# Announcing gate/up weights one expert later and loading down weights earlier in the expert stream of a hybrid decoder step

## The diff under test

SyncE's loop over the experts is reordered. Before, iteration x waits for the gate/up weights of expert x+1 and announces them, then waits for the down weights of x and announces them, and then issues the down load of x+1. After, iteration x announces the gate/up weights of x itself, issues the down load of x+1 as soon as the down weights of x-1 are copied, and only then waits for the down weights of x. So the down load of x+1 no longer waits for the landing of gate/up x+1 and of down x, and the announcement of gate/up x+1 now stands behind the landing of down x and the issue of gate/up x+3. The loads of xf and gate2 move from behind the loop into iteration NE - 3 = 29, ahead of the down load of expert 31.

```diff
-                sp.wait_ge(gu_loaded[3], 32)
-                sp.sem_inc(gu_here, 1)
                 for x in range(NE):
-                    if x + 1 < NE:
-                        sp.wait_ge(gu_loaded[x % 3], 32 * ((x + 3) // 3))
-                        sp.sem_inc(gu_here, 1)
-                    sp.wait_ge(dn_loaded[(x - 1) % 2 if x else 2], 16 * ((x + 1) // 2 if x else 1))
-                    sp.sem_inc(dn_here, 1)
+                    sp.wait_ge(gu_loaded[(x - 1) % 3 if x else 3], 32 * ((x + 2) // 3 if x else 1))
+                    sp.sem_inc(gu_here, 1)
                     if x >= 2 and x + 1 < NE:
                         e = expert_at(x + 1)
                         sp.wait_ge(down_copied, copied_down(x - 1))
                         load_down(x + 1, e)
+                    sp.wait_ge(dn_loaded[(x - 1) % 2 if x else 2], 16 * ((x + 1) // 2 if x else 1))
+                    sp.sem_inc(dn_here, 1)
                     if x == 0:
                         sp.wait_ge(vector_once, IDXS_READY)
                         sp.wait_ge(tensor_once, TOKS_MM)
...
                         load_gate_up(x + 3, e)
-                chunks = copied_gate_up(NE - 3)
-                sp.wait_ge(gate_copied, chunks)
-                sp.wait_ge(up_copied, chunks)
-                for t in range(2, NT):
-                    sp.dma_start(xf[t], xp1_d[t * P:(t + 1) * P, :]).then_inc(xf_loaded[t], 16)
-                sp.dma_start(gate2, mod_d[0:1, 5 * D:6 * D].to_broadcast([P, D])).then_inc(rows2n_loaded, 16)
-                sp.dma_start(xf[NT][0:DEC, :], xp1_d[SEQ:SEQ + DEC, :]).then_inc(xf_loaded[NT], 16)
+                    if x == NE - 3:
+                        chunks = copied_gate_up(x)
+                        sp.wait_ge(gate_copied, chunks)
+                        sp.wait_ge(up_copied, chunks)
+                        for t in range(2, NT):
+                            sp.dma_start(xf[t], xp1_d[t * P:(t + 1) * P, :]).then_inc(xf_loaded[t], 16)
+                        sp.dma_start(gate2, mod_d[0:1, 5 * D:6 * D].to_broadcast([P, D])).then_inc(rows2n_loaded, 16)
+                        sp.dma_start(xf[NT][0:DEC, :], xp1_d[SEQ:SEQ + DEC, :]).then_inc(xf_loaded[NT], 16)
```

## What the kernel has to compute

```python
def hmoe(v, w_rg, b_rg, w_re, b_re, w_gate, w_up, w_down):
    ...
    gate = jnp.take_along_axis(pg, g_sel[:, None], axis=1) * jax.nn.softmax(top_v, axis=-1)
    eid = (g_sel[:, None] * EXPERTS_PER_GROUP + top_i).reshape(-1).astype(jnp.int32)
    ...
    def expert_block(args):
        xb, e = args
        hb = jax.nn.silu(xb @ w_gate[e]) * (xb @ w_up[e])
        return hb @ w_down[e]
    ypad = lax.map(expert_block, (xpad.reshape(NB, MOE_BLOCK, D), blk_e)).reshape(P, D)
    ys = (ypad[dest] * gw_s[:, None]).astype(v.dtype)
    return jnp.zeros((T, D), v.dtype).at[tok_s].add(ys)
...
        xp = layer_norm(alpha * xp + mp[:, 5] * f[:n_p].reshape(xp.shape), ln2_g[l], ln2_b[l])
```

## Where the time went without the edit

| what | value |
|---|---|
| median of 3 runs | 1532.29 us (1528.99 to 1532.94) |
| the profiled execution's own time | 1532.29 us |
| its span in the trace | 1530.7 us |
| PE busy over the span | 1363.9 us (89%) |
| DVE busy over the span | 952.7 us (62%) |
| DMA bytes, mean rate | 365.87 MB, 239 GB/s |
| chain that ended last: PE, DMA | 28%, 21% of the span |
| of which `ring<-in_w_down_dram` | 18% |

### One profiled run, no edit

The page is one execution under the profiler, slowest core; times in us unless marked ns, Lnnn a source line. Parts: engine busy times, 40 slices in busy tenths (PEclk is TensorE's granted clock), DMA queues, the critical chain, the costliest instruction groups (busy, mean ns, idle before and its releaser), DMA issues.

```text
span 1530.7 us, 38250 instructions
## 1 busy us (share of the span) xinstructions
PE 1363.9 (89%) x13487; PEld 1007.7 (66%) x13487; DVE 952.7 (62%) x1702; ACT 572.6 (37%) x886; POOL 293.7 (19%) x325
## 2 busy tenths in 40 slices
PE   4799999999999999789999449998899899999954
PEld 3688989999888888578588435544455455555521
DVE  5755553968999988877677565443444353351639
ACT  3322331535655565732232103433343243241522
POOL 4000002211000000200000013333333343443400
PEclk9899999999999999899999769999999999999977
DMA  9666414644333435832232949999999998978684
GB/s 280 192 244 235 157 42 148 214 154 143 113 112 115 124 113 186 309 97 92 77 98 77 388 168 404 407 407 406 407 407 397 407 363 352 407 291 329 242 304 154
DMA packets 169586, 365.87 MB, mean 239 GB/s; under 512 B 16040, under 2 KB 94944, under 8 KB 166312
## 3 DMA queue, kind: packets, MB, share of 16 engines
q1 hardware_dynamic: 150616, 308.72, 55.2%
q0 software_dynamic: 18320, 54.08, 10.1%
q10 hardware_dynamic: 576, 2.10, 0.5%
HBM read 324.06 MB, written 45.63 MB: 242 GB/s over the span
## 4 chain that ended last, share of the span: by engine, by line
PE 28%; DMA 21%; DVE 6%; issue 2%; SPq 1%; DVEq 1%; ACT 0%; POOLq 0%; ACTq 0%
DMA ring<-in_w_down_dram 18%; PE PS L2071 10%; PE PS L2202 7%; PE PS L2220 4%; PE PS L2102 1%; PE PS L2137 1%; DMA ring<-in_w_up_dram 1%; PE PS L2190 1%; PE PS L2211 1%; DMA wo_raw<-in_w_out_dram 1%; DVE ring L2649 1%; DVE ring L2654 1%; PE PS L2094 1%; DVE ring L2663 1%; SPq L1678 1%
## 5 line engine op out<-in xcount | busy, mean ns | idle before, releaser
L939 PE MATMUL PS<-big 128*128 128x344 f32 x2592 | 425.9, 325 | 1.7 <-DVE big L1192 1.7
L939 PEld LDWEIGHTS PS<-big 128*128 128x128 f32 x2592 | 414.9, 191 | 10.4 <-issue 6.7
L2202 PE MATMUL PS<-ring,arena 128*32 128x256 f32 x5248 | 300.9, 381 | 0.5 <-DVE arena L2539 0.5
L2202 PEld LDWEIGHTS PS<-ring,arena 128*32 128x32 f32 x5248 | 162.1, 110 | 113.9 <-issue 14.6
L2220 PE MATMUL PS<-ring,arena 128*32 128x256 f32 x2624 | 166.7, 397 | 23.8 <-DVE arena L2547 23.8
L1835 POOL DMA_INDIRECT arena<-v_d,icur x84 | 103.3, 1230 | 285.6 <-DVE icur L2551 159.1
L2002 ACT ACTIVATE ring<-ring 128x1024 f32 x124 | 121.1, 1048 | 58.7 <-PE PS L2202 58.7
L2220 PEld LDWEIGHTS PS<-ring,arena 128*32 128x32 f32 x2624 | 79.1, 113 | 81.1 <-DVE arena L2547 25.6
L1843 POOL DMA_INDIRECT f_d<-arena,scur x82 | 103.2, 1259 | 66.7 <-issue 44.9
L2543 DVE SCALAR_TENSOR_TENSOR arena<-arena,PS 128x128 f32<-128x128 f32 x82 | 23.6, 288 | 140.2 <-ACT arena L1979 91.8
L2594 DVE COPY ring<-ring 128x4096 f32 x31 | 72.5, 2339 | 57.8 <-SPq L1712 44.7
(11 more groups left out here) (469 smaller groups left out, 1831.5 us busy)
## 6 DMA issues: line engine op xcount, KB each, us to landing
ring<-in_w_gate_dram SPq DMA_DIRECT2D x32, 2048.0 KB, 14.7
ring<-in_w_up_dram SPq DMA_DIRECT2D x32, 2048.0 KB, 20.3
ring<-in_w_down_dram SPq DMA_DIRECT2D x32, 2048.0 KB, 10.2
arena<-in_w_ada_dram SPq DMA_DIRECT2D x16, 1024.0 KB, 6.7
arena<-in_w_in_dram SPq DMA_DIRECT2D x20, 512.0 KB, 8.0
upper<-in_w_ada_dram SPq DMA_DIRECT2D x8, 1024.0 KB, 11.5
upper<-in_w_in_dram SPq DMA_DIRECT2D x16, 512.0 KB, 4.0
arena<-acs_d SPq DMA_DIRECT2D x8, 1024.0 KB, 4.8
```

What stands on the lines that cost most here:

```text
L939: mm = pe.matmul(PS[:, 3 * b + a, 0:CU], wss[b][:, i, k, :], us[:, j, k, a * CU:(a + 1) * CU], start=(k == 0 and (i, j) == PARTS[0]), stop ...
L2202: mm = pe.matmul(PS[32 * g:32 * g + 32, 3, 0:FH], xT[:, c, CAP * q:CAP * q + CAP], wcur[:, w:w + FH], start=(q == 0 and c == 0), stop=(q = ...
```

## Expected

The prediction took the weight stream (403 GB/s) to bound the experts' stage up to 1207 us and PE from 1258 to 1424. Its terms, 0 + 4.7 - 2, gave about +2.7 us: 1535 us, from 1528 to 1543.

## Measured

New time over old: 1.0121, so slower.

| | before | after |
|---|---|---|
| median of 4 runs each | 1531.28 us | 1549.34 us |
| ratio | | 1.0121, 95% interval 1.0102 to 1.0141 |
| the profiled execution's own time | 1532.29 us | 1546.65 us |
| its span in the trace | 1530.7 us | 1545.0 us |

The change made the kernel slower by 1.2%, about 18 us. In the two profiles the first gate/up product of the experts starts at 914.46 us (before) and 910.23 us (after), for reasons ahead of the code that changed; from there to the end it is 616.2 us before and 634.8 us after, so the two profiles hold the loss too, and all of it lies behind that point.

The account below looks back on a forecast made before the run.

Parts of the forecast that it names:

- such delays vanish in the wait for the next down weights, 0 us, at most a few: At expert 6, later up copies were to be absorbed while the next down copy idled 5.45 us: 0 us, at most a few.
- An earlier down load brings nothing: Experts' stage, up to 1207 us and 1258 to 1424: issuing a down load earlier was expected to gain nothing in either.
- The delay: At expert 6, VectorE's up-weight copy was to start about 3.4 us later, its announcement standing behind expert 8's up-load issue.
- The end: Seven loads ahead of down 31 were to make it land 4 to 5 us later, counted as 4.7 us.
- given back by the last scatter: At the end, the moved loads no longer compete with the last scatter, which may give back 2 us.
- The way to slower that the forecast named: Late announcements not hidden because PE has work left: three of 3.4 us on top, 1545 us; slower had chance 0.35.

## Looking back

### Why the prediction was wrong

The forecast was 1535 us, 2.7 us or 0.2% over the kernel before, and so no change; the measured time is 1549.34 us, 18 us over it. The main cause is the late announcement of the gate/up weights, that is, of SyncE's signal that lets ScalarE and VectorE copy a new expert's weights: with that alone made late in the kernel before, the time rose to 1549.98 us, and with it alone put back in the changed kernel, the time fell to 1533.74 us.

- **The step that failed: "such delays vanish in the wait for the next down weights, 0 us, at most a few".** The forecast read this wait at expert 6, in the part that the weight stream bounds, and carried the result over to all experts. From 1258 to 1424 us PE is busy for 165.71 of 166 us, so there is no such wait to vanish in. The forecast had seen this row, but took from it only that an earlier load gains nothing there, not what a later announcement costs there. Each group of a big and two small experts lost 5.1 to 5.5 us between 1240 and 1445 us, 16 us for three groups.

- **Up to 1207 us the step held roughly.** At expert 6 PE now waits 4.16 us for the gate copy, and the waits for down weights next to it, 1.89 and 3.48 us before, are gone. The loss up to 1240 us is 2.7 us, within the "at most a few".

- **"An earlier down load brings nothing" held.** The weight stream moved 403 GB/s up to 1207 us before and 405 after, and the order of the experts' loads is the same. The kernel with the early down load and the early xf loads but without the late announcement (1533.74 us) and the one with the xf loads alone moved (1534.32 us) agree within their intervals. The early down load alone was not tried; that it is neutral rests on this pair.

- **The delay was read at the wrong engine.** The forecast put it at 3.4 us, from VectorE's copy of expert 6's up weights; that copy came 3.7 us later, counted from the first gate/up product, so the figure was good for it. But ScalarE's copy of the gate weights is due first, and at expert 6 it came 8.7 us later. At the first of the three groups it starts 1.2 us after the previous down copy begins when the announcement is put back, and 5.5 us after with the late one. In between lie the rest of that down copy, for which SyncE now waits ahead of the announcement, and 2.9 us of SyncE's own work, from 1242.72 to 1245.63: three issues of 0.37 to 0.46 us and two rounds of register loads. In ScalarE's program the read-out of the previous unit stands behind the gate copy, so it came late as well, and PE stood for 3.8 us. With the announcement moved ahead of the register loads and the gate/up issues, these waits shrank to 1.5 us and the kernel took 1537.09 us.

- **PE's clock added to it.** After such a wait the gate/up product of 64 matmuls took 5.01 us instead of 3.66: the granted clock was 0.57 in the 4 us behind the wait. 3.8 us and the 1.35 us more for the product make 5.1 of the 5.1 to 5.5 us of a group. The forecast had no term for this.

- **The end was the one loss foreseen, and alone it was sized low.** Seven loads ahead of the last down load (six of xf, the rows for the last layer norm, and gate2) were put at 4.7 us, less 2 us given back by the last scatter, a figure for which the forecast named no row. With those loads alone moved, the last down copy came 7.2 us later, the last scatter took 2.12 instead of 5.37 us, and the time rose by 4.8 us. In the changed kernel this is hidden: the last units come later than the weights, and what is paid instead is the announcement of expert 30, held behind the issue of these loads (a wait of PE of 7.3 us).

- **The way to slower that the forecast named was this one, with a price of 10 us:** late announcements that are not hidden, because PE has work left, three times 3.4 us. It had the mechanism, and its number three matches the three groups, though it did not say where they lie; each delay was about 5.3 us, not 3.4.

The Trainium skill (page "DMA: Bandwidth & Descriptors", section "Issuing engines are not separate DMA queues") says that spreading DMAs over engines saves only the sequencer's time to start them, which is usually small beside the transfer. The issues at 1242.89 to 1245.63 us agree: each took 0.37 to 0.46 us, and a load of 2 MB takes about 5 us at 405 GB/s. Up to 1207 us the trace differs: there the issue at 982.51 us took 5.74 us, as long as a transfer. In both places the time stood ahead of a signal, not beside a transfer, and so on the critical path.

### What to carry to other kernels

An engine that both feeds a queue and announces what has landed should announce first: each issue and register load ahead of an announcement delays the consumer, and the price is read at the consumer that is due first: here that was ScalarE's gate copy and not VectorE's up copy. A delay that one stage absorbs in a wait is paid in a stage where the limiting engine never waits (5.1 to 5.5 us for 4.3 us of lateness here), so price a later signal stage by stage. "It waits for nothing" says that an earlier load gains nothing there; it also says that nothing there hides a delay.

### What the runs showed of the hardware

Behind PE's long waits its clock was low, and behind the short ones it was full. Four microseconds behind a wait of 3.8 us in the changed kernel (us, PE, PEld, DVE, ACT and POOL busy, granted clock, DMA share, GB/s):

```profile
1250.00:1254.00 4.00, 3.88 (x38) 1.92 (x42) 1.68 (x3) 0.62 (x3) 3.02 (x2) 0.57 1.03 423
```

The same behind a wait of 1.5 us and behind one of 3.6 us, both in the kernel that announces ahead of the register loads and the gate/up issues:

```profile
1249.20:1253.20 4.00, 4.00 (x67) 2.60 (x67) 1.67 (x3) 0.50 (x2) 3.01 (x2) 1.00 1.01 408
...
1452.00:1456.00 4.00, 4.00 (x42) 2.56 (x45) 1.24 (x3) 0.35 (x2) 2.69 (x2) 0.58 1.02 396
```

At a mean clock of 0.57, most of the stretch at the lower level of 1.2 GHz, PE began 38 matmuls in the time in which it began 67 at 2.4 GHz. The Trainium skill (page "TensorE: Matmul & The Clock Gate", section "What's actually happening") says that the clock drops to 1.2 GHz after the engine idles and is released by activity; the trace agrees, with 3.8 and 3.6 us of idle time before the low clock and 1.5 us before the full one. So a wait of 3.8 us cost 5.1 us with the slower product behind it, while groups with a wait of 1.5 us lost 1.2 to 1.7 us.

The issue of a load is not of fixed length: the up load at 982.51 us took SyncE 5.74 us, the one at 1245.17 us 0.46 us, both of 2 MB. Everything behind it in SyncE's order stood as long: the copies that the announcement behind the first one released began at 988.59 us. What makes an issue long was not tried.
